# Scattering the experts' results in three one-pass products of high and low parts, with one buffer pair for y

## The chip, the cores and the metric

The kernel runs on one core of one Trainium2 chip. The metric is the device time of one launch in microseconds (us), the median of the runs shown. Five engines work side by side and meet only through semaphores: TensorE (PE in the profile, with its weight loads as PEld), VectorE (DVE), ScalarE (ACT), GpSimd (POOL) and SyncE (SP), which here issues nearly all of the DMA transfers.

## The reference

256 tokens of width 1024 pass through two residual layers. Layer 0 mixes the tokens with chunked band attention and multi-scale pooling, layer 1 with a spatial gating unit and stick-breaking attention. Each mixer is followed by the mixture of experts, which is the part that the change touches: a top-1 group of 4, then the top 2 of 8 SwiGLU experts in it.

```python
for g in range(N_GROUPS):
    hid = jax.nn.silu(jnp.einsum('nd,edf->nef', xt, w_gate[g])) * \
        jnp.einsum('nd,edf->nef', xt, w_up[g])
    hid = hid * combine[:, g, :, None].astype(hid.dtype)
    out = out + jnp.einsum('nef,efd->nd', hid, w_down[g],
                           preferred_element_type=jnp.float32)
...
h = h + hierarchical_moe(rms_norm(h, ffn_norm[layer]), ...)
```

All inputs and the output are float32, 1 MB of activations and about 229 MB of weights.

## The kernel before

**The weights are one stream.** All weights are cut into 218 chunks of 128 x 2048 floats (1 MB) in the order in which they are used: chunks 0 to 11 are the mixer of layer 0, 12 to 107 its experts, 108 to 121 the mixer of layer 1 (`PROJ1` = 108 is its first), 122 to 217 its experts. SP issues the transfers in that order, one or two chunks each, into 25 places in the on-chip memory. A place is refilled when TensorE has used the chunk in it (`place_free`, which waits on `w_used` for mixer chunks and on `moe_used` for experts' chunks). Chunk 108 comes in two pieces, and each has its own semaphore.

**The mixers** multiply in three one-pass products each: ScalarE rounds a chunk to its high part (`split_hi`, line 315), VectorE takes the rest as the low part (`split_lo`, line 324), and TensorE does high x high, high x low and low x high (`three`, lines 332 to 334).

**The experts** are computed four at a time, eight such groups (`QUADS`) in a layer, q = 0 to 7. A group has 8 gate-and-up chunks (k = 0 to 7) and 4 down chunks (i = 0 to 3, each for a quarter of the output's columns). TensorE's order in `experts_pe` is: gate and up products (`gate_up_pe`, line 1433), in between the scale of the rows (`row_scale_pe`) and the turning of the token selection (`turn_pick_pe`), then the gather of the next group's tokens (`gather_pe`, line 1412), then `down_pe` (line 1461) for the four quarters, with `scatter_pe` in between. The scatter brings the 128 expert rows back to their tokens: quarter i of the result, y, is multiplied by `pickT`, the weighted selection, and accumulates in bank 4 + i over all eight groups. It is one fp32 product for each of the two token tiles, and the trace shows each of them as two matmul records of 256 columns (line 1489).

Before the change ScalarE copies each quarter from its bank to y (line 1581), y has two buffers (quarter i goes to buffer i % 2), and a scatter waits for its copy (`y_ready`). Scatters 0 and 1 of a group run between its down products; scatters 2 and 3 run in the next group after its gate-and-up chunk k = 1. In the last group of layer 0 scatter 2 stands ahead of the last down product and scatter 3 after it.

**At the end of layer 0** the residual is added quarter by quarter (`h_dve`, line 1591), TensorE turns each finished quarter (`turn_pe`, line 422), ScalarE and VectorE make the high and low parts of the turned activations (`turned_hi`, line 446; `turned_lo`, line 453) and of chunk 108 (lines 315 and 324), and the mixer of layer 1 begins (`odd_pe`, first product on line 332). ScalarE's program has, in this order: the copies of y for quarters 0, 1 and 2, `turned_hi` of the first quarter, the rounding of the first piece of chunk 108, then the copy of y for quarter 3.

**Ahead of the last group** of either layer (`SPILL_AT` = 7) TensorE, ScalarE and VectorE load a flag and jump over the code for experts with more than 32 tokens (`spill_pe`, branch on line 1642). With these inputs it is always skipped.

```python
for q in range(QUADS):
    if q == SPILL_AT:
        spill_pe(pe, layer)
    for k in range(GU_CHUNKS):
        gate_up_pe(pe, layer, q, k)
        ...
        if k == 1 and q:
            scatter_pe(pe, layer, q - 1, 2)
            scatter_pe(pe, layer, q - 1, 3)
```

## Time and profile before

| | |
|---|---|
| three runs | 582.52, 582.98, 584.12 us; median 582.98 us |
| the profiled execution | a span of 582.6 us from its first to its last instruction |
| busy in it | PE 536.5 us (92%), PEld 337.7, DVE 186.2, ACT 179.0, POOL 19.4 |
| DMA | 234.66 MB, 403 GB/s over the span |
| TensorE's mean granted clock | 0.979 of full speed |

A PE that is busy for 92% of the span isn't thereby the limit: it is busy for other reasons in the mixers than with the experts. The stretches have to be looked at one by one. The profiled execution lies 0.4 us under the median of the runs and 0.1 us over the fastest.

### The profile page before, as it was taken

What the parts mean: (1) busy time and instruction counts of PE and PEld (TensorE: products, weight loads), DVE (VectorE), ACT (ScalarE), POOL (GpSimd) and SP (SyncE); (2) the same over time, 40 slices, a digit from 0 to 9 for tenths busy, and PEclk for the clock granted to TensorE, in tenths of its full rate; (3) what the DMA queues carried; (4) which work ended last, traced back from release to release, by engine and by line L of the source; (5) the groups of instructions that cost most, each with busy time, mean ns of one, the idle gap of its engine ahead of it and who ended that gap; (6) DMA issues with size and microseconds to landing.
All of it is one profiled execution on the core that took longest, in us unless ns stands there. A gap on an engine that the chain in (4) does not pass through costs nothing.

```text
span 582.6 us, 9409 instructions
## 1 busy us (share of the span) xinstructions
PE 536.5 (92%) x3980; PEld 337.7 (58%) x3980; DVE 186.2 (32%) x315; ACT 179.0 (31%) x339; POOL 19.4 (3%) x38
## 2 busy tenths in 40 slices
PE   8999999999999997787899999999999999995776
PEld 6878787555545544252588878875555455451423
DVE  4897845311101101010474476453111011010102
ACT  5655825111011111010484797351110111110101
POOL 1017000000000000000000000000000000000000
PEclk9999999999999999897999999999999999999979
DMA  8999999999999999999999995698999999999995
GB/s 285 426 428 417 422 420 419 401 425 430 426 422 430 424 427 427 426 428 415 425 422 427 419 391 202 261 422 343 427 429 429 426 425 427 427 425 426 428 416 213
DMA packets 24530, 234.66 MB, mean 403 GB/s; under 512 B 2720, under 2 KB 3872, under 8 KB 6176
## 3 DMA queue, kind: packets, MB, share of 16 engines
q1 hardware_dynamic: 23824, 231.83, 95.5%
q0 software_dynamic: 656, 2.14, 0.9%
q8 instruction: 35, 0.57, 0.4%
q14 instruction: 15, 0.12, 0.1%
HBM read 232.91 MB, written 1.05 MB: 402 GB/s over the span
## 4 chain that ended last, share of the span: by engine, by line
PE 66%; DMA 25%; ACT 4%; DVE 3%; issue 2%; SPq 1%; another core or an unknown queue 0%; ACTq 0%
DMA raw<-stream 25%; PE psum L1433 15%; PE psum L1412 7%; PE psum L1489 7%; PE psum L332 7%; PE psum L333 7%; PE psum L334 7%; PE psum L1461 7%; PE psum L1504 1%; PE psum L638 1%; ACT whi L315 1%; PE psum L1470 1%; ACT hid L1574 1%; PE psum L1253 1%; DVE pb L668 1%
## 5 line engine op out<-in xcount | busy, mean ns | idle before, releaser
L1433 PE MATMUL psum<-raw,x 128*32 128x512 f32 x688 | 91.1, 638 | 24.5 <-issue 12.3
L324 DVE TENSOR_TENSOR raw_lo<-raw,whi 128x1024 fp32r<-128x1024 f32 (+1 forms) x54 | 64.1, 1209 | 31.4 <-ACT whi L315 31.3
L1489 PE MATMUL psum<-y,pickT 128*128 128x256 f32 x256 | 69.5, 404 | 0.0
L1412 PEld LDWEIGHTS psum<-pick,h 128*128 128x128 f32 x512 | 59.0, 193 | 17.1 <-issue 14.8
L1384 DVE TENSOR_TENSOR pick<-pick,lists 128x256 f32<-128x256 f32 x16 | 6.8, 425 | 181.1 <-PE psum L1504 181.1
L1489 PEld LDWEIGHTS psum<-y,pickT 128*128 128x128 f32 x256 | 45.6, 194 | 31.9 <-issue 27.5
L1412 PE MATMUL psum<-pick,h 128*128 128x128 f32 x512 | 62.8, 280 | 1.0 <-DVE pick L1376 1.0
L315 ACT CAST whi<-raw 128x1024 fp32r<-128x1024 f32 (+1 forms) x54 | 53.5, 1015 | 29.4 <-PE psum L334 25.0
L332 PE MATMUL psum<-whi,hnT_hi 128*128 128x512 f32 x144 | 57.3, 398 | 1.7 <-DVE raw_lo L324 1.7
L333 PE MATMUL psum<-whi,hnT_lo 128*128 128x512 f32 x144 | 57.0, 396 | 0.0
L1433 PEld LDWEIGHTS psum<-raw,x 128*32 128x32 f32 x688 | 20.0, 113 | 63.7 <-issue 52.8
L334 PE MATMUL psum<-raw_lo,hnT_hi 128*128 128x512 f32 x144 | 56.7, 394 | 0.0
L1461 PE MATMUL psum<-raw,hid 128*32 128x256 f32 x768 | 48.6, 383 | 6.5 <-ACT hid L1574 6.0
L1581 ACT COPY y<-psum 128x256 f32<-128x256 f32 x64 | 23.8, 372 | 81.3 <-PE psum L1461 81.3
L1433 PE MATMUL psum<-late,x 128*32 128x512 f32 x320 | 40.9, 599 | 2.6 <-DMA late<-stream 2.6
L1461 PEld LDWEIGHTS psum<-raw,hid 128*32 128x32 f32 x768 | 21.7, 109 | 27.0 <-ACT hid L1574 9.1
L1424 DVE TENSOR_TENSOR x<-psum,cst 128x512 f32<-128x512 f32 (+2 forms) x38 | 23.1, 608 | 40.5 <-PE psum L1412 40.3
L1561 ACT COPY rowscale<-psum 128x1 f32<-128x1 f32 x16 | 2.5, 159 | 102.4 <-PE psum L1504 102.4
L332 PEld LDWEIGHTS psum<-whi,hnT_hi 128*128 128x128 f32 x144 | 27.1, 188 | 10.0 <-issue 3.0
L334 PEld LDWEIGHTS psum<-raw_lo,hnT_hi 128*128 128x128 f32 x144 | 27.0, 187 | 5.9
L333 PEld LDWEIGHTS psum<-whi,hnT_lo 128*128 128x128 f32 x144 | 27.1, 188 | 5.7
L1602 DVE SCALAR_TENSOR_TENSOR hid<-psum,rowscale,hid 128x256 f32<-128x256 f32 x16 | 7.7, 484 | 56.5 <-ACT hid L1568 56.5
(226 smaller groups left out, 518.4 us busy)
## 6 DMA issues: line engine op xcount, KB each, us to landing
raw<-stream SPq DMA_DIRECT2D x55, 2048.0 KB, 34.5
raw<-stream SPq DMA_DIRECT2D x47, 1024.0 KB, 13.3
late<-stream SPq DMA_DIRECT2D x17, 2048.0 KB, 31.8
late<-stream SPq DMA_DIRECT2D x22, 1024.0 KB, 13.0
raw<-stream SPq DMA_DIRECT2D x4, 512.0 KB, 20.7
late_alone<-stream SPq DMA_DIRECT2D x2, 1024.0 KB, 9.8
xT<-x_turned SPq DMA_DIRECT2D x4, 256.0 KB, 6.0
raw<-stream SPq DMA_DIRECT2D x4, 256.0 KB, 5.4
```

The lines of the kernel that those rows point to most:

```text
L315: nc.scalar.copy(whi[:, n % SPLIT, cols], chunk(c)[:, cols]).then_inc(hi_done, 1)
L324: nc.vector.tensor_tensor(raw_lo[PLACE[c].place][:, cols], chunk(c)[:, cols], whi[:, n % SPLIT, cols].bitcast(F32), ALU.subtract).then_inc ...
L332: nc.tensor.matmul(out_ap, hi, w_hi, start=first, stop=False)
L333: nc.tensor.matmul(out_ap, lo, w_hi, start=False, stop=False)
L334: return nc.tensor.matmul(out_ap, hi, w_lo, start=False, stop=last)
L1412: mm = nc.tensor.matmul(psum[:, b, (k - ks[0]) * P:(k - ks[0] + 1) * P], h[:, t, k * P:(k + 1) * P], pick[:, t, :], start=(t == 0), stop=( ...
L1424: nc.vector.tensor_tensor(x[:, ks[0]:ks[0] + len(ks), :], bank(b, len(ks) * P).rearrange("p (k s) -> p k s", k=len(ks)), cst[:, n:n + len( ...
L1433: nc.tensor.matmul(psum[rows, b, :], lhs[:, rows], chunk(c)[:, e * W4:(e + 1) * W4], start=start, stop=stop).then_inc(moe_used, 1)
L1461: mm = nc.tensor.matmul(psum[rows, 2 + i % 2, 0:QUARTER], hidT[:, j, rows], chunk(c)[:, cols:cols + QUARTER], start=(j == 0), stop=(j == 1))
L1489: nc.tensor.matmul(psum[:, 4 + i, t * QUARTER:(t + 1) * QUARTER], pickT[:, t * P:(t + 1) * P], y[:, i % 2, :], start=(q == 0 and t == 0), ...
L1581: nc.scalar.copy(y[:, i % 2, :], bank(2 + i % 2, QUARTER)).then_inc(m.y_ready, 1)
L1602: nc.vector.scalar_tensor_tensor(hid[:], psum[:, 0, FF:2 * FF], rowscale[:], hid[:], ALU.mult, ALU.mult).then_inc(m.hid_ready, 1)
```

## The change

`pickT` and y are each kept as a high part, which is rounded to the one-pass format (F32R), and a low part, the rest. A scatter becomes three one-pass products for each token tile: high x high, low x high, high x low. ScalarE makes the high parts with the copies that it did anyway; VectorE makes the low parts with a new subtraction from the same bank (`pickT_lo_dve` once and `y_lo_dve` four times in a group). What waited for `y_ready` or `pickT_ready` now waits for the low part. y's memory holds one pair, so the copy of a quarter waits for the scatter of the quarter before it; only the last group of a layer has a second pair, in memory that its gather no longer needs. Scatter 2 of a group moves to the very start of the next group, ahead of the spill branch; scatter 3 stays after k = 1. In the last group VectorE's additions to h stand between the subtractions: y_lo 0, y_lo 1, h 0, y_lo 2, h 1, y_lo 3, h 2. The tile of zeros and the spill flags move into other tiles.

```diff
         def odd_act(act):
+            act.wait_ge(m.scattered, 2 * DOWN_CHUNKS * QUADS - 2)
             turned_hi(act, 2, hnT_hi1, (1,))
...
-        x, y = at("x", [P, KD, P], 0), at("y", [P, 2, QUARTER], 4)
+        y = [(at(f"y_hi{n}", [P, QUARTER], kib, F32R), at(f"y_lo{n}", [P, QUARTER], kib + 1, F32R))
+             for n, kib in enumerate((4, 2))]
+
+        def y_parts(q, i):
+            return y[int(q == QUADS - 1 and i % 2 == 0)]
...
         def scatter_pe(pe, layer, q, i):
-            pe.wait_ge(m.pickT_ready, no(layer, q) + 1)
-            pe.wait_ge(m.y_ready, DOWN_CHUNKS * no(layer, q) + i + 1)
+            pe.wait_ge(m.pickT_lo_ready, no(layer, q) + 1)
+            pe.wait_ge(m.y_lo_ready, DOWN_CHUNKS * no(layer, q) + i + 1)
...
-                nc.tensor.matmul(psum[:, 4 + i, t * QUARTER:(t + 1) * QUARTER], pickT[:, t * P:(t + 1) * P], y[:, i % 2, :],
-                                 start=(q == 0 and t == 0), stop=(q == QUADS - 1), skip_group_check=True
-                                 ).then_inc(m.scattered, 1)
+            y_hi, y_lo = y_parts(q, i)
...
+                nc.tensor.matmul(dst, pickT_hi[:, tokens], y_hi[:], start=(q == 0 and t == 0), stop=False,
+                                 skip_group_check=True)
+                nc.tensor.matmul(dst, pickT_lo[:, tokens], y_hi[:], start=False, stop=False, skip_group_check=True)
+                nc.tensor.matmul(dst, pickT_hi[:, tokens], y_lo[:], start=False, stop=(q == QUADS - 1),
+                                 skip_group_check=True).then_inc(m.scattered, 1)
...
             for q in range(QUADS):
+                if q:
+                    scatter_pe(pe, layer, q - 1, 2)
                 if q == SPILL_AT:
                     spill_pe(pe, layer)
...
                     if k == 1 and q:
-                        scatter_pe(pe, layer, q - 1, 2)
                         scatter_pe(pe, layer, q - 1, 3)
...
+        def pickT_lo_dve(dve, layer, q):
+            dve.wait_ge(m.pickT_hi_ready, no(layer, q) + 1)
+            nc.vector.tensor_tensor(pickT_lo[:], psum[:, 1, 0:S], pickT_hi[:].bitcast(F32), ALU.subtract
+                                    ).then_inc(m.pickT_lo_ready, 1)
+
+        def y_lo_dve(dve, layer, q, i):
+
+            y_hi, y_lo = y_parts(q, i)
+            dve.wait_ge(m.y_hi_ready, DOWN_CHUNKS * no(layer, q) + i + 1)
+            nc.vector.tensor_tensor(y_lo[:], bank(2 + i % 2, QUARTER), y_hi[:].bitcast(F32), ALU.subtract
+                                    ).then_inc(m.y_lo_ready, 1)
...
                 for i in range(DOWN_CHUNKS):
                     act.wait_ge(moe_used, EACH * (c + GU_CHUNKS + i + 1))
-                    if i >= 2:
-
-                        act.wait_ge(m.scattered, 2 * DOWN_CHUNKS * no(layer, q) + 2 * (i - 1))
-                    nc.scalar.copy(y[:, i % 2, :], bank(2 + i % 2, QUARTER)).then_inc(m.y_ready, 1)
+                    in_use = 2 * DOWN_CHUNKS * no(layer, q) + 2 * (i if q < QUADS - 1 else max(i - 1, 0))
+                    if in_use:
+
+                        act.wait_ge(m.scattered, in_use)
+                    nc.scalar.copy(y_parts(q, i)[0][:], bank(2 + i % 2, QUARTER)).then_inc(m.y_hi_ready, 1)
...
                 if q < QUADS - 1:
                     x_dve(dve, layer, q + 1)
-
-            h_dve(dve, layer, range(3 if layer == 0 else 4))
+                for i in range(DOWN_CHUNKS):
+                    y_lo_dve(dve, layer, q, i)
+                    if q == QUADS - 1 and i:
+                        h_dve(dve, layer, (i - 1,))
+
+            if layer == 1:
+                h_dve(dve, layer, (3,))
```

**Where instructions stand now.** On VectorE, at the end of layer 0's experts and the start of layer 1's mixer, the program before has these rows (pick is the weighting of the selection, hid the gate times up, h the residual, hnT_lo and raw_lo the low parts for the mixer):

```order
L1384 TENSOR_TENSOR pick<-pick,lists 128x256
L1602 SCALAR_TENSOR_TENSOR hid<-psum,rowscale,hid 128x256
L1591 TENSOR_TENSOR h<-psum,h 128x2x256 x3
L453 SCALAR_TENSOR_TENSOR hnT_lo_107<-psum,cst,hnT_hi_106 128x256 x2
L324 TENSOR_TENSOR raw_lo_49<-raw_65,whi 128x1024
L1591 TENSOR_TENSOR h<-psum,h 128x2x256
```

and the changed one these:

```order
L1633 SCALAR_TENSOR_TENSOR hid<-psum,rowscale,hid 128x256
L1578 TENSOR_TENSOR y_lo_133<-psum,y_hi_132 128x256
L1578 TENSOR_TENSOR y_lo_131<-psum,y_hi_130 128x256
L1620 TENSOR_TENSOR h<-psum,h 128x2x256
L1578 TENSOR_TENSOR y_lo_133<-psum,y_hi_132 128x256
L1620 TENSOR_TENSOR h<-psum,h 128x2x256
L1578 TENSOR_TENSOR y_lo_131<-psum,y_hi_130 128x256
L1620 TENSOR_TENSOR h<-psum,h 128x2x256
L455 SCALAR_TENSOR_TENSOR hnT_lo_106<-psum,cst,hnT_hi_105 128x256 x2
L326 TENSOR_TENSOR raw_lo_49<-raw_65,whi 128x1024
```

The third addition to h, and with it everything for the mixer, now stands behind the subtraction for y's last quarter.

On ScalarE, at the same place, the program before has (whi is the high part of a weight chunk, raw_65 holds chunk 108):

```order
L1581 COPY y<-psum 128x256 x3
L446 ACTIVATE hnT_hi_106<-psum,cst 128x256 x2
L315 CAST whi<-raw_65 128x1024
L1581 COPY y<-psum 128x256
L446 ACTIVATE hnT_hi_106<-psum,cst 128x256 x2
```

and the changed one:

```order
L1610 CAST y_hi_132<-psum 128x256
L1610 CAST y_hi_130<-psum 128x256
L1610 CAST y_hi_132<-psum 128x256
L448 ACTIVATE hnT_hi_105<-psum,cst 128x256 x2
L317 CAST whi<-raw_65 128x1024
L1610 CAST y_hi_130<-psum 128x256
L448 ACTIVATE hnT_hi_105<-psum,cst 128x256 x2
```

The order is the same, and the copies fill two buffers in turn.

On TensorE, at the end of group 6 of layer 0, the program before has (from the second scatter to the branch over the spill code):

```order
L1489 MATMUL psum<-y,pickT 128x256 x2
L1461 MATMUL psum<-raw_67,hid 32x256 x8
L1619 TENSOR_LOAD spill
L1619 ISA x2
L1642 COMPARE_AND_BRANCH
```

and the changed one (from the last down product on):

```order
L1472 MATMUL psum<-raw_67,hid 32x256 x8
L1502 MATMUL psum<-y_hi_130,pickT_hi 128x256
L1504 MATMUL psum<-y_hi_130,pickT_lo 128x256
L1505 MATMUL psum<-y_lo_131,pickT_hi 128x256
L1502 MATMUL psum<-y_hi_130,pickT_hi 128x256
L1504 MATMUL psum<-y_hi_130,pickT_lo 128x256
L1505 MATMUL psum<-y_lo_131,pickT_hi 128x256
L1657 TENSOR_LOAD stat
L1657 ISA x2
L1680 COMPARE_AND_BRANCH
```

A scatter of six products has come between the last down product and the load of the flag.

## Rows read from the trace of the kernel before

**Rows 1.** The page's first line

```profile
span 582.6 us, 9409 instructions
```

**Rows 2.** Engines' busy time by stretch; the last columns: granted clock, DMA share, GB/s

```profile
197.00:286.00 89.00, 72.90 (x624) 37.74 (x617) 9.36 (x17) 10.58 (x30) 0.00 (x0) 0.92 1.01 424
351.00:358.00 7.00, 7.00 (x34) 5.80 (x33) 2.87 (x4) 5.41 (x5) 0.00 (x0) 1.00 0.05 19
397.00:571.00 174.00, 154.61 (x1370) 80.58 (x1372) 22.49 (x47) 22.61 (x61) 0.00 (x0) 0.97 1.01 424
```

**Rows 3.** Waits of SP's queue: us in total, times, longest

```profile
SPq L276 <- PE psum L334: 131.9, 26, 11.9
```

**Rows 4.** The chain that ended last, its end: start us, us, what

```profile
488.86 87.32 DMA raw<-stream x2
576.32 1.07 PE psum L1461 x16
577.39 1.94 PE psum L1489 x8
579.35 0.69 DVE h L1591
```

**Rows 5.** The chain followed back from 172 us, a group of layer 0

```profile
160.69 1.93 PE psum L1461 x32
162.62 1.06 PE psum L1489 x4
163.68 1.00 PE psum L1461 x16
...
168.46 1.93 PE psum L1489 x8
```

**Rows 6.** Groups of instructions by line and shape: busy us, mean ns of one

```profile
L1581 ACT COPY y<-psum 128x256 f32<-128x256 f32 x64 | 23.8, 372 | 81.3 <-PE psum L1461 81.3
...
L1424 DVE TENSOR_TENSOR x<-psum,cst 128x256 f32<-128x256 f32 x6 | 2.5, 425 | 12.7 <-PE psum L1412 12.7
```

**Rows 7.** TensorE in order of time, layer 1's mixer: start us, us, instruction

```profile
362.81 0.28 PE L966 MATMUL psum<-stick_hi,ones 128*128 128x256 f32 x1
362.93 0.40 PE L964 MATMUL psum<-stick_hi,tri 128*128 128x512 f32 x1
```

**Rows 8.** The branch over the spill code, both layers: ns min/median/max, first and last start

```profile
L1642 PEldq COMPARE_BRANCH  x2: 6032/6221/6410, 259.6 to 550.3; - x2
```

**Rows 9.** The chain around it in layer 0, groups 6 and 7

```profile
266.16 3.64 PE psum L1433 x16
269.80 2.09 PE psum L1489 x8
```

**Rows 10.** The transfer of chunk 108's first piece: issue (start in us), then us to landing

```profile
L265 SPq DMA_DIRECT2D raw<-stream x1: 4226/4226/4226, 250.6 to 250.6; - x1
...
DMA to landing us min/median/max: 35.7/35.7/35.7
```

**Rows 11.** ScalarE in order of time, end of layer 0

```profile
286.71 1.04 ACT L315 CAST whi<-raw 128x1024 fp32r<-128x1024 f32 x1
287.95 0.37 ACT L1581 COPY y<-psum 128x256 f32<-128x256 f32 x1 [0.20 <-PE psum L1461]
```

**Rows 12.** VectorE there

```profile
286.85 0.69 DVE L1591 TENSOR_TENSOR h<-psum,h 128x512 f32<-128x512 f32 x1 [0.61 <-PE psum L1489]
287.45 0.87 DVE L453 SCALAR_TENSOR_TENSOR hnT_lo<-psum,cst,hnT_hi 128x256 fp32r<-128x256 f32 x2
288.24 1.22 DVE L324 TENSOR_TENSOR raw_lo<-raw,whi 128x1024 fp32r<-128x1024 f32 x1
```

**Rows 13.** TensorE there

```profile
280.45 1.93 PE L1461 MATMUL psum<-raw,hid 128*32 128x256 f32 x32 [0.46 <-ACT hid L1574]
...
286.74 1.07 PE L1461 MATMUL psum<-late,hid 128*32 128x256 f32 x16
...
289.60 0.47 PE L332 MATMUL psum<-whi,hnT_hi 128*128 128x512 f32 x1
```

More of the change, by code:

```diff
@@ L197, in hybrid_kernel @@
         cst = fixed("cst", [P, C_N])
-        stat = fixed("stat", [P, 176])
-        zeros = fixed("zeros", [P, P], F32R)
-        spill = fixed("spill", [P, 2], I32)
+        stat = fixed("stat", [P, 168])
+        pickT_lo = fixed("pickT_lo", [P, S], F32R)
+        zeros = pickT_lo[:, 0:P]
+        spill = stat[:, 164:166].bitcast(I32)
         arena = taken[0]
@@ L363, in keep_warm_pe @@
             for _ in range(n):
-                nc.tensor.matmul(bank(3), zeros[:], zeros[:].unsqueeze(1).to_broadcast([P, 4, P]), start=True, stop=True, skip_group_check=True)
+                nc.tensor.matmul(bank(3), zeros, zeros.unsqueeze(1).to_broadcast([P, 4, P]), start=True, stop=True, skip_group_check=True)
         ssq, ss, rms, rstd = stat[:, 0:4], stat[:, 4:6], stat[:, 6:8], stat[:, 160:162]
@@ L1222, in hybrid_kernel @@
                  "pick_begun", "pick_ready", "pickw_ready", "gathered", "x_ready", "gate_ready", "hid_ready", "hid_turned",
-                 "hidT_ready", "pickT_turned", "pickT_ready", "y_ready", "scattered", "h_added")
-        spill_sems = [sems(f"spill{i}", "h_turned", "hgT_ready", "landed", "gu_done", "gate_ready", "hid_ready",
-                           "hid_turned", "hidT_ready", "y_done") for i in range(2)]
+                 "hidT_ready", "pickT_turned", "pickT_hi_ready", "pickT_lo_ready", "y_hi_ready", "y_lo_ready", "scattered",
+                 "h_added")
+        spill_sems = [sems(f"spill{i}", "turned", "copied", "landed", "gu_done", "gate_ready", "hid_ready",
+                           "y_done") for i in range(2)]
         def moe_pool_loads(pool, layer):
@@ L1550, in pickT_act @@
                 act.wait_ge(m.scattered, 2 * DOWN_CHUNKS * no(layer, q))
-            nc.scalar.copy(pickT[:], psum[:, 1, 0:S]).then_inc(m.pickT_ready, 1)
+            nc.scalar.copy(pickT_hi[:], psum[:, 1, 0:S]).then_inc(m.pickT_hi_ready, 1)
+        def pickT_lo_dve(dve, layer, q):
[7 more added lines that the diff above has]
+                                    ).then_inc(m.y_lo_ready, 1)
         def experts_act(act, layer):
@@ L1600, in experts_dve @@
                     pick_dve(dve, layer, q + 1)
+                if q:
+                    pickT_lo_dve(dve, layer, q)
                 dve.wait_ge(m.gate_ready, no(layer, q) + 1)
```

36 lines of the change are left out of this document (20 added, 16 removed).

## The prediction

> **What bounds the kernel now.** I read the profile by stretches first, because its totals mislead: TensorE is the busiest engine, yet with the experts it mostly waits for weights. The profiled span is 582.6 us [rows 1], 0.4 us under the median of the three runs (582.98), so I work out differences in the trace and add them to that median.
>
> The table by stretch shows the transfers at a share of 1.01 and 424 GB/s through the later experts of layer 0 and again from 397 to 571 us, with TensorE busy for 72.90 of 89 us in the first of them [rows 2]. There the stream of weights sets the time, and a cheaper TensorE instruction only lengthens a wait. Between them lies the mixer of layer 1, where it is the other way round: from 351 to 358 us TensorE is busy for 7.00 of 7.00 us and the transfers stand at 19 GB/s [rows 2], since all 25 places are full and SP's queue waits for TensorE to finish mixer chunks, 131.9 us in all [rows 3]. So the time is a sum of three parts: the stream up to the first chunks of layer 1's mixer; TensorE's way through that mixer until places come free and the stream runs again; the stream to its end plus a tail. The chain shows the last part: 87.32 us of transfer, the last down product at 576.32 us, two scatters of 1.94 us, an addition at 579.35 us [rows 4]. A change with the experts can move the end in two places only: the moment at which layer 1's mixer starts, which shifts all that comes behind it one to one, and the tail.
>
> **A scatter's price.** Now a scatter is four records in 1.06 us, two in a row take 1.93 us; a down product is 1.00 us, the first two together 1.93 us [rows 5]. New are six one-pass products of 256 columns, each with other weights. The mixer has just this shape: line 966's product of 256 one-pass columns is followed by the next one's start, with other weights, 0.12 us later [rows 7]. Six are 0.72 us; I add 0.1 us for the first load and take s = 0.8 us. The lower bound is 0.72 us; the upper one is a load that is never hidden, a second 0.12 us each, 1.44 us. Rows 7 are the very form, so I stay near the low end.
>
> A rule speaks against it. The Trainium skill ("TensorE: Matmul & The Clock Gate", Part 3, The mechanism) says that a weight load overlaps a running matmul only when it goes to another row group, and these products all use the full array. By it every product would pay its load too; by row 7's pitch it doesn't. What that would do is rival C.
>
> **The price of one y pair.** A y copy starts 1.21 us after its down product (286.74 to 287.95 us) [rows 11, 13] and takes 0.37 us [rows 6]. The subtraction is new; its nearest row is VectorE's 128 x 256 operation from PSUM, 0.43 us [rows 6], with 0.05 us (an estimate from the gaps between the rows) on either side. So the low part of y 0 is there 1.21 + 0.37 + 0.05 + 0.43 + 0.05 = 2.1 us after the first down product starts, and the first two down products last 1.93 us: TensorE waits 0.17 us. Quarters 1 and 2 start their copy when the scatter before is done: 0.1 + 0.37 + 0.05 + 0.43 + 0.05 = 1.0 us, as long as the down product that runs meanwhile, so no wait. In a usual group the four scatters cost 0.17 + 4 x 0.8 = 3.4 us, now 1.06 + 1.06 + 1.93 = 4.05 us: TensorE gains about 0.65 us in each of 14 groups, in stretches where it waits for the stream anyway or runs ahead of it. Where it is ahead, the places it frees earlier don't matter, as the stream is already at its full rate. Worth nothing. The low part of pickT (0.43 us once a group) has the last three gate-and-up chunks as cover; without them it would cost its 0.43 us.
>
> **The start of layer 1's mixer.** TensorE's path there begins with the late landing of group 6's weights; from then on it is paced by itself.
>
> Group 6 today: from the first down product to the last one's start 1.93 + 1.06 + 1.00 + 1.06 = 5.05 us; the flag is loaded and the branch issued behind it. After: to the moved scatter's start 1.93 + 0.17 + 0.8 + 1.0 + 0.8 + 1.0 = 5.7 us, and the flag now waits for y's third low part. The branch stalls TensorE for 6.03 to 6.41 us [rows 8] and that stays. So group 7 begins 0.65 us later than at 266.16 us. Behind k = 1 one scatter stands instead of two (2.09 us [rows 9] becomes 0.8): 1.3 us won, 0.65 us net. Down products start at 279.8 instead of 280.45 us. The last one stands today 6.29 us behind that (286.74) [rows 13], with three scatters in between; after, each is 0.2 us cheaper (1.0 to 0.8) and one wait of 0.17 us is new, so 6.29 - 0.6 + 0.17 = 5.9 us behind, at 285.7 us. TensorE is 1 us early.
>
> That is lost on the two engines behind it. ScalarE's program has the rounding of chunk 108's first piece ahead of y's last copy. That piece lands at 250.6 + 35.7 = 286.3 us [rows 10], by the stream alone; rounding takes 1.04 us [rows 11], so the last copy starts at 287.4 us, though its product was ready (285.7 + 1.21 = 286.9 us). It ends at 287.75, its subtraction at 288.2 us. Now VectorE: today the third addition starts at 286.85 us, the activations' low part at 287.45, the weights' low part at 288.24 us, the mixer's first product at 289.60 us [rows 12, 13], 2.75 us after the addition. In the changed program that addition stands behind the last subtraction, so it starts at 288.1 to 288.2 us, and the mixer at 290.8 to 290.95 us. That is **1.3 us later**. What is late next: the fourth addition and the low parts of the second piece, which follow on VectorE while TensorE works through the first piece's twelve products, as today; no further loss. All of the mixer, the release of its places and the stream behind them move by the same 1.3 us.
>
> **The tail.** After the last down product, at 576.32 us, today two scatters run to 579.33 us [rows 4]. After: copy, subtraction and hand-overs 2.1 us, then one scatter of 0.8 us: 579.2 us, and the fourth addition starts by 579.3 us. Gain 0.1 us.
>
> **Sum:** +1.3 - 0.1 = +1.2 us, 582.98 + 1.2 = **584.2 us**. By its own bounds: with the mixer's start 0.9 us (all hand-overs short) to 2 us later (the scatter at 1.0 us, hand-overs long), 583.8 to 584.9 us.
>
> **The rivals.**
> A. The scatter's saving reaches the end. 64 scatters x 0.2 to 0.3 us would be 13 to 19 us, about 566 us. For it: TensorE is 92% busy. Against: the flat 424 GB/s [rows 2].
> B. The mixer starts when TensorE gets there, 0.9 us earlier: 582.1 us. For it: today the scatters end just as the mixer begins. The limit is chunk 108's first piece, 286.3 + 1.04 + 1.22 us and hand-overs = 288.7 us. Against: the order on VectorE, which is fixed. It holds if the last copy of y didn't wait for the rounding.
> C. (other side) Weight loads aren't hidden. At the bound of 1.44 us a scatter, group 6 loses another 1.3 us ahead of its third scatter, group 7 wins only 0.65 us behind k = 1 instead of 1.3, and then pays 0.64 us more for each of three scatters. The last down product is ready 3.9 us later than I have it, 3.4 us beyond the slack of 0.5 us: 587.6 us. Against: rows 7.
> D. (other side) The branch over the spill code stalls longer in layer 0. I have TensorE's path 0.5 us ahead of ScalarE's (286.9 to 287.4); from 0.5 us on, each further microsecond of stall is one of the total, and a shorter stall gains nothing. It differs by 0.4 us between the layers already [rows 8], and the code around it changes length. At 1.5 us more: 585.2 us. The Trainium skill ("Runtime: NRT & Kernel Launch", Instruction fetch mechanics) says that a taken branch out of the fetched pages waits for a transfer of the target; two stalls of 6 us beside a full stream agree, and would vary with it.
>
> **How the numbers follow.** The three runs spread over 1.6 us, so about 0.3% (1.75 us) is what can be told from no change: 581.2 to 584.7 us. The sum holds with 0.57, of which 0.1 lies over 584.7; B 0.12; D 0.2, of which 0.14 lies over; C 0.04; A 0.02; the rest (0.05) is split. Faster: 0.05; slower: 0.1 + 0.14 + 0.04 + 0.02 = 0.3; same: 0.65. The likeliest is the sum, 584.2 us. The range takes in B (582.1, a little above it) and most of D: 582.4 to 586.0 us.
>
> **What the profile after would show.** Right: a scatter's six products in 0.7 to 0.8 us; groups of layer 0 that run ahead of the stream 0.6 to 0.7 us shorter than today; transfers flat at 424 GB/s in the same stretches; the first product of layer 1's mixer near 290.9 us with VectorE's third addition, behind the last subtraction, near 288.2 us; the same shift at the last transfer's landing; the tail unchanged. Wrong: a mixer that starts before 289.6 us, a pitch near 0.24 us in the scatters, a y copy that starts ahead of chunk 108's rounding, or a stall at the branch beyond 7 us.

## The result, and the profile after

The changed kernel takes 587.29 us (median of 6 runs, 585.95 to 588.48), the kernel before, run beside it, 583.27 us (6 runs, 582.52 to 584.34). The ratio is 1.0068 [1.0052, 1.0083]: 4 us slower (0.68%), where I had forecast 1.2 us and a range up to 586.0. Run again, the ratio was 1.0057 [1.0035, 1.0078], 3.3 us.

Every run of these two kernels lies about 1.7 us above its profiled span (the profiled execution after: span 584.4, own time 586.11 us). So the profiled execution before, with its span of 582.6 us, was one of the longer ones and not, as I wrote, 0.4 us under the median.

The first profile of the changed kernel, engines by stretch (busy time, then granted clock, DMA share, GB/s), against [rows 1, 2]; the second and the third stretch are read 2 us later, as layer 1 begins later:

```profile
span 584.4 us, 9777 instructions
```

```profile
197.00:286.00 89.00, 71.50 (x666) 38.09 (x659) 17.36 (x36) 10.76 (x30) 0.00 (x0) 0.94 1.01 423
353.00:360.00 7.00, 7.00 (x34) 5.75 (x33) 2.87 (x4) 5.41 (x5) 0.00 (x0) 1.00 0.02 7
399.00:573.00 174.00, 153.29 (x1427) 82.30 (x1429) 37.68 (x83) 22.60 (x61) 0.00 (x0) 0.97 1.01 423
```

The stream is as full as before (423 GB/s for 424 in both long stretches), TensorE is busy for a little less of it (71.50 us for 72.90), and SP's queue waits the same 131.9 us for the mixer's places [rows 3]:

```profile
SPq L278 <- PE psum L336: 131.9, 26, 13.3
```

A scatter on TensorE (start, duration, instruction; in brackets the wait and who ended it), against [rows 5]:

```profile
255.61 0.36 PE L1502 MATMUL psum<-y_hi,pickT_hi 128*128 128x256 f32 x1 [0.26 <-DVE y_lo L1578]
255.80 0.28 PE L1504 MATMUL psum<-y_hi,pickT_lo 128*128 128x256 f32 x1
255.92 0.28 PE L1505 MATMUL psum<-y_lo,pickT_hi 128*128 128x256 f32 x1
256.04 0.28 PE L1502 MATMUL psum<-y_hi,pickT_hi 128*128 128x256 f32 x1
256.16 0.28 PE L1504 MATMUL psum<-y_hi,pickT_lo 128*128 128x256 f32 x1
256.28 0.28 PE L1505 MATMUL psum<-y_lo,pickT_hi 128*128 128x256 f32 x1
256.49 1.07 PE L1472 MATMUL psum<-raw,hid 128*32 128x256 f32 x16
```

From the first product to the next down product it is 0.88 us. The products start 0.12 us apart (0.19 behind the first), though each has other weights than the one before it.

A whole group that neither waits for weights nor runs at the lower clock, from its first down product to the next group's chunk k = 2 (TensorE before, then after):

```profile
160.69 1.93 PE L1461 MATMUL psum<-raw,hid 128*32 128x256 f32 x32 [0.46 <-ACT hid L1574]
...
170.32 1.06 PE L1433 MATMUL psum<-late,x 128*32 128x512 f32 x8
```

```profile
161.74 1.93 PE L1472 MATMUL psum<-raw,hid 128*32 128x256 f32 x32 [0.46 <-ACT hid L1602]
163.93 0.36 PE L1502 MATMUL psum<-y_hi,pickT_hi 128*128 128x256 f32 x1 [0.26 <-DVE y_lo L1578]
...
166.82 1.07 PE L1472 MATMUL psum<-raw,hid 128*32 128x256 f32 x16
167.96 0.35 PE L1502 MATMUL psum<-y_hi,pickT_hi 128*128 128x256 f32 x1
...
171.60 0.64 PE L1444 MATMUL psum<-late,x 128*32 128x512 f32 x4
```

It was 9.63 us and is 9.86, so the group became 0.23 us longer, where the prediction has it 0.6 to 0.7 us shorter. All such groups agree, ten in a profile before and eight after. The four scatters fell from 4.05 to 3.54 us, but the three stretches from a down product to what follows it rose from 1.86, 1.00 and 0.89 us to 2.19, 1.14 and 1.14: TensorE waits there for the low part of a quarter, and the copies of quarters 1 and 2 can't start until the scatter before has freed the one pair of y.

The start of layer 1's mixer, TensorE, ScalarE and VectorE in turn, against [rows 11 to 13]:

```profile
286.40 1.07 PE L1472 MATMUL psum<-late,hid 128*32 128x256 f32 x16
287.40 0.66 PE L424 MATMUL psum<-cst,h 128*128 128x128 f32 x4
289.42 0.66 PE L424 MATMUL psum<-cst,h 128*128 128x128 f32 x4 [1.36 <-DVE h L1620]
...
291.43 0.47 PE L334 MATMUL psum<-whi,hnT_hi 128*128 128x512 f32 x1 [0.63 <-DVE raw_lo L326]
```

```profile
287.00 1.04 ACT L317 CAST whi<-raw 128x1024 fp32r<-128x1024 f32 x1 [0.36 <-DMA raw<-stream]
287.95 0.36 ACT L1610 CAST y_hi<-psum 128x256 fp32r<-128x256 f32 x1
```

```profile
288.35 0.42 DVE L1578 TENSOR_TENSOR y_lo<-psum,y_hi 128x256 fp32r<-128x256 f32 x1 [2.29 <-ACT y_hi L1610]
288.69 0.68 DVE L1620 TENSOR_TENSOR h<-psum,h 128x512 f32<-128x512 f32 x1
289.29 0.87 DVE L455 SCALAR_TENSOR_TENSOR hnT_lo<-psum,cst,hnT_hi 128x256 fp32r<-128x256 f32 x2
290.07 1.22 DVE L326 TENSOR_TENSOR raw_lo<-raw,whi 128x1024 fp32r<-128x1024 f32 x1
```

Before, TensorE went from the last down product (286.74) to the mixer (289.60) without waiting for VectorE, which had done its third addition meanwhile. Now that addition comes behind y's last copy and subtraction, TensorE waits 1.36 us for it and 0.63 us for what follows it, and the mixer starts at 291.43 us, 1.83 us later. From here on "the way" is the time from layer 0's last down product to the mixer's first product: 2.86 us before, 5.03 us after.

### The profile page after: what moved, and what is told of

The parts are those of the page before. It is cut to its first block, busy times and chain, and to the rows that moved or that the text cites. A ratio compares the mean times of both kernels' runs of the same rounds, so it can differ in the third digit from the quotient of the medians.

```text
span 584.4 us, 9777 instructions
## 1 busy us (share of the span) xinstructions
PE 531.2 (91%) x4108; PEld 340.1 (58%) x4108; DVE 220.0 (38%) x395; ACT 179.1 (31%) x339; POOL 18.5 (3%) x38
## 3 DMA queue, kind: packets, MB, share of 16 engines
HBM read 232.91 MB, written 1.05 MB: 400 GB/s over the span
## 4 chain that ended last, share of the span: by engine, by line
PE 56%; DMA 32%; DVE 4%; ACT 4%; issue 2%; SPq 1%; ACTq 0%
DMA raw<-stream 32%; PE psum L1444 13%; PE psum L1423 7%; PE psum L334 6%; PE psum L335 6%; PE psum L336 6%; PE psum L1472 5%; PE psum L1502 3%; PE psum L1504 1%; PE psum L1505 1%; PE psum L1519 1%; PE psum L640 1%; ACT whi L317 1%; PE psum L1264 1%; PE psum L1481 1%
## 5 line engine op out<-in xcount | busy, mean ns | idle before, releaser
L1578 DVE TENSOR_TENSOR y_lo<-psum,y_hi 128x256 fp32r<-128x256 f32 x64 | 27.2, 425 | 100.5 <-ACT y_hi L1610 100.5
L1610 ACT CAST y_hi<-psum 128x256 fp32r<-128x256 f32 x64 | 23.8, 372 | 96.4 <-PE psum L1505 69.3
L1444 PEld LDWEIGHTS psum<-raw,x 128*32 128x32 f32 x688 | 18.8, 112 | 57.7 <-issue 46.4
L1502 PEld LDWEIGHTS psum<-y_hi,pickT_hi 128*128 128x128 f32 x128 | 24.1, 188 | 40.1 <-issue 40.1
L1502 PE MATMUL psum<-y_hi,pickT_hi 128*128 128x256 f32 x128 | 41.6, 325 | 5.8 <-DVE y_lo L1578 3.7
L1504 PE MATMUL psum<-y_hi,pickT_lo 128*128 128x256 f32 x128 | 36.0, 282 | 0.0
L1505 PE MATMUL psum<-y_lo,pickT_hi 128*128 128x256 f32 x128 | 35.9, 280 | 0.0
```

The source lines that it names most:

```text
L1444: nc.tensor.matmul(psum[rows, b, :], lhs[:, rows], chunk(c)[:, e * W4:(e + 1) * W4], start=start, stop=stop).then_inc(moe_used, 1)
L1502: nc.tensor.matmul(dst, pickT_hi[:, tokens], y_hi[:], start=(q == 0 and t == 0), stop=False, skip_group_check=True)
L1504: nc.tensor.matmul(dst, pickT_lo[:, tokens], y_hi[:], start=False, stop=False, skip_group_check=True)
L1505: nc.tensor.matmul(dst, pickT_hi[:, tokens], y_lo[:], start=False, stop=(q == QUADS - 1), skip_group_check=True).then_inc(m.scattered, 1)
L1578: nc.vector.tensor_tensor(y_lo[:], bank(2 + i % 2, QUARTER), y_hi[:].bitcast(F32), ALU.subtract).then_inc(m.y_lo_ready, 1)
```

## The experiments

### The same two kernels again: what repeats and what is spread

The two kernels unchanged, for three more profiles of each.

> The changed kernel once more, for a second profile of it. Its first profiled execution (span 584.4 us) is among the two shortest of six; the others lie up to 2.3 us above it. Order theory (the mixer of layer 1 starts later because of the order on ScalarE and VectorE, everything behind shifts): the mixer's first product lies near 291.4 us again, the span follows it one to one, and a longer execution has it later by as much as it is longer. Rival 1, the stream: the first piece of chunk 108 lands later than 287 us by as much as the span is longer. Rival 2, TensorE's way through groups 6 and 7 (branch stall, half clock): the last down product of layer 0 starts later than 286.4 us, with the piece landed on time. Rival 3: the extra lies behind the mixer's start, in its products or in layer 1's experts. The median is expected at 587.3, between 586.5 and 588.

> The kernel before once more, for a second profile of it: how much the landing of chunk 108's first piece, the branch stall and the mixer's start (286.26, 6.41 and 289.60 us in the first) vary without any change. If the stream varies by itself, the piece's landing moves by 0.5 us or more and the span with it; if not, all three lie within 0.3 us.

> A third profile of the changed kernel. Clock theory, second form: an execution of 587 us or more has the clock at half within 280 to 296 us, at the end of layer 0 or the start of the mixer; one near 586 has it only before 270 us, or for less than 2 us of what TensorE does there. Rival: an execution of 587 us or more with the clock at full from 271 to 300 us.

> A third profile of the kernel before. Late-TensorE theory: in the timed executions of the kernel before TensorE reaches the last down product of layer 0 earlier than in those of the changed kernel, as the code for many tokens costs the changed kernel 1.9 us and the kernel before 0.2 us; an execution of the kernel before near its median of 583.5 us has that product at 285.6 to 286.2 us, where three profiles of the changed kernel have 286.40, 287.22 and 287.47 us. Rival: it is spread alike in both (286.0 to 287.5 us), and what differs is only the way from there to the mixer's first product, 2.86 us before and 4.70 to 5.03 us after.

> A fourth profile of the kernel before, for the same two theories: the last down product at 285.6 to 286.2 us for an execution near 583.5 us, or alike in both kernels. In both, 2.86 us from there to the mixer's first product, unless chunk 108 lands less than 0.5 us ahead of that down product.

> A fourth profile of the changed kernel. Late-TensorE theory: the last down product at 287.2 us or later when the execution takes 587 us, 4.7 us ahead of the mixer's first product. Rival: it lies at 286.0 to 286.6 us in an execution near 587 us, and the time is lost behind the mixer's start.

Read from the eight profiles, in us (the last down product is that of layer 0, the mixer that of layer 1; the tail is from the last landing of the stream to the end of the span):

| profile | span | chunk 108's first piece landed | last down product | mixer's first product | the way between the two | tail |
|---|---|---|---|---|---|---|
| before, first | 582.6 | 286.26 | 286.74 | 289.60 | 2.86 | 6.4 |
| before, second | 583.1 | 286.66 | 287.02 | 289.88 | 2.86 | 6.5 |
| before, third | 581.5 | 286.26 | 285.50 | 288.74 | 3.24 | 6.4 |
| before, fourth | 582.3 | 286.69 | 286.42 | 289.27 | 2.85 | 6.4 |
| after, first | 584.4 | 286.97 | 286.40 | 291.43 | 5.03 | 6.5 |
| after, second | 584.1 | 286.93 | 287.22 | 291.92 | 4.70 | 6.5 |
| after, third | 585.2 | 286.63 | 287.47 | 292.17 | 4.70 | 6.5 |
| after, fourth | 586.3 | 286.24 | 287.31 | 292.01 | 4.70 | 7.5 |

The means of the spans differ by 2.63 us (582.38 and 585.00). At the mixer's start the difference is already 2.51: **1.83 us** on the way from the last down product (2.95 and 4.78) and **0.68 us** because that product comes later (286.42 and 287.10). The landing differs by 0.2 us. The tail adds 0.3, nearly all in one execution, and between the mixer's start and the last landing it is 0.2 us less, with a spread of its own (286.3 to 286.7 us before, 285.7 to 286.8 after).

So of the expectation for after_again the mixer's place holds roughly (291.92 us), but the span didn't follow it one to one: it was 0.3 us shorter with a mixer 0.5 us later. Of the rivals it was TensorE's way, not the stream, that moved the mixer: in the second profile the clock was at half from 280.9 to 284.3 us. The landing varies by 0.4 us without any change. The late-TensorE theory has about its value for the third profile before and the fourth after (287.31 us, 4.70 us ahead of the mixer); the fourth before, 286.42 us, lies outside the range that the theory gave. The third profile after (586.87 us) has the clock at full from 274 to 296 us, which speaks for the rival of the clock theory.

In the third profile of the changed kernel ScalarE isn't behind the rounding any more; y's last copy waits for TensorE, and the rest follows as in the first (ScalarE, then VectorE):

```profile
287.58 1.04 ACT L317 CAST whi<-raw 128x1024 fp32r<-128x1024 f32 x1
288.68 0.37 ACT L1610 CAST y_hi<-psum 128x256 fp32r<-128x256 f32 x1
```

```profile
289.08 0.42 DVE L1578 TENSOR_TENSOR y_lo<-psum,y_hi 128x256 fp32r<-128x256 f32 x1 [1.98 <-ACT y_hi L1610]
289.43 0.68 DVE L1620 TENSOR_TENSOR h<-psum,h 128x512 f32<-128x512 f32 x1
```

### The order on VectorE

The addition alone moved ahead (h2_first), and with it the low part of the first turned quarter (lo_first):

```diff
+                    if layer == 0 and q == QUADS - 1:
+                        h_dve(dve, layer, ((), (0,), (1, 2), ())[i])
+                        if i == 2:                                          # lo_first only
+                            turned_lo(dve, 2, hnT_hi1, hnT_lo1, (0,))       # and not in odd_dve
-                    if q == QUADS - 1 and i:
+                    elif q == QUADS - 1 and i:
                         h_dve(dve, layer, (i - 1,))
```

> The changed kernel with VectorE's third addition of layer 0 ahead of the subtraction for y's last quarter; nothing else. Order theory: the addition (0.69 us) leaves the chain from y's last copy to the mixer's first product, which becomes copy, subtraction, low part of the activations, low part of chunk 108: the first product 0.6 to 0.7 us earlier than in the changed kernel, 290.7 to 290.9 us, and the median 586.6 where the changed one is 587.3. Rival (the mixer starts late because the first piece of chunk 108 lands late, or TensorE gets there late): the order doesn't matter, the same median within 0.2 us.

> The changed kernel with VectorE's third addition and the low part of the first turned quarter ahead of the subtraction for y's last quarter of layer 0, so that only the subtraction and the low part of chunk 108's first piece stand behind y's last copy. Order theory: the mixer's first product follows the end of that copy by 0.05 + 0.42 + 1.22 + 0.1 = 1.8 us where the kernel with the addition alone moved needs 2.5 (287.30 to 289.82 us), another 0.7 us off: median 585.0 where that one has 585.7 and the changed kernel 587. Rival (what remains lies with TensorE or the stream): the same 585.7 within 0.3 us.

h2_first: 585.72 us, 1.0044 [1.0029, 1.0059] of the kernel before. lo_first: 584.89 us, 1.0028 [1.0015, 1.0041]. In us over the kernel before, that is 2.6 [1.7, 3.4] and 1.6 [0.9, 2.4], where the changed kernel has 3.3 to 4.0. Each step goes the way that the order theory had it, by 0.8 to 1.4 and by 0.9 us for the 0.6 to 0.7 expected; the intervals of neighbours overlap, so only the two steps together are clear of the noise. The way is 4.25 us in the one and 3.32 in the other. VectorE in lo_first, and TensorE behind it:

```profile
287.01 0.87 DVE L455 SCALAR_TENSOR_TENSOR hnT_lo<-psum,cst,hnT_hi 128x256 fp32r<-128x256 f32 x2
287.92 0.42 DVE L1577 TENSOR_TENSOR y_lo<-psum,y_hi 128x256 fp32r<-128x256 f32 x1
288.26 1.22 DVE L326 TENSOR_TENSOR raw_lo<-raw,whi 128x1024 fp32r<-128x1024 f32 x1
```

```profile
286.30 1.07 PE L1471 MATMUL psum<-late,hid 128*32 128x256 f32 x16
287.30 1.09 PE L424 MATMUL psum<-cst,h 128*128 128x128 f32 x8
289.62 0.47 PE L334 MATMUL psum<-whi,hnT_hi 128*128 128x512 f32 x1 [0.19 <-DVE raw_lo L326]
```

The opposite test puts the order alone into the kernel before:

```diff
                 dve.wait_ge(m.scattered, 2 * DOWN_CHUNKS * no(layer, QUADS - 1) + 2 * i + 2)
+                if (layer, i) == (0, 2):
+                    dve.wait_ge(m.y_ready, DOWN_CHUNKS * QUADS)
```

> The kernel before with one wait more: VectorE's third addition of layer 0 also waits for the copy of y's last quarter, so that it stands behind that copy as in the changed kernel (there is no subtraction here). Order theory: from the last down product to the mixer's first product it takes 1.2 + 0.4 for the copy, then 0.05 + 0.60 + 0.78 + 1.22 + 0.1 on VectorE, 4.3 us where the kernel before needs 2.86; the mixer starts 1.4 us later and the median is 584.6 to 585.0 where the kernel before has 583.5. If a start so much later costs more than itself (the whole 3.5 us of the change come from the order), it is 586 or more. Rival (the order is harmless where TensorE brings its scatters): 583.5 within 0.4 us.

585.17 us (584.6 to 585.0 expected), 1.0033 [1.0020, 1.0046]; the way is 4.44 us (286.20 to 290.64), 4.3 expected:

```profile
287.89 0.69 DVE L1593 TENSOR_TENSOR h<-psum,h 128x512 f32<-128x512 f32 x1 [2.19 <-ACT y L1581]
288.50 0.87 DVE L453 SCALAR_TENSOR_TENSOR hnT_lo<-psum,cst,hnT_hi 128x256 fp32r<-128x256 f32 x2
289.28 1.22 DVE L324 TENSOR_TENSOR raw_lo<-raw,whi 128x1024 fp32r<-128x1024 f32 x1
```

So the order by itself costs 1.9 us [1.2, 2.7], about half of what the change costs, without any change to the scatters.

The third variant moves y's last quarter bodily into the mixer:

```diff
-                scatter_pe(pe, layer, QUADS - 1, 3)          # layer 0
             odd_block(0, (0,), (0,))
-            turn_pe(pe, m.h_added, QUARTERS_ADDED, (3,))
+            scatter_pe(pe, 0, QUADS - 1, 3)
             odd_block(0, (0,), (1,))
+            turn_pe(pe, m.h_added, QUARTERS_ADDED, (3,))
...
             split_lo(dve, PROJ1, (0,))
-            h_dve(dve, 0, (3,))
+            y_lo_dve(dve, 0, QUADS - 1, 3)
             turned_lo(dve, 2, hnT_hi1, hnT_lo1, (1,))
             split_lo(dve, PROJ1, (1,))
+            h_dve(dve, 0, (3,))
...
+                    if (layer, q, i) == (0, QUADS - 1, 3):       # the third addition comes at once
+                        h_dve(dve, layer, (2,))
+                        continue
```

> The changed kernel with the whole end of y's last quarter moved into the mixer of layer 1: VectorE's subtraction behind the low part of chunk 108's first piece, TensorE's last scatter behind that piece's twelve products, the fourth addition and the turning of the fourth quarter behind the second piece. Order theory: the mixer now starts by the landing of the piece alone: landing 286.3 to 287.0, rounding 1.04, subtraction 1.22, hand-overs: first product at 288.8 to 289.5 us, 1.9 to 2.6 us earlier than in the changed kernel, median 584.7 to 585.4 if all of it reaches the end. If the order is the whole loss of 4 us, the median falls to 583.3 or below. Rival (the loss lies in the stream or in TensorE's way to the mixer or behind it): it stays above 586.5.

It came out no better than the changed kernel: 588.08 us, 1.0075 [1.0055, 1.0095]. The mixer does start 2.48 us after the landing, as expected, though the piece landed later in this execution than I had allowed for (287.84 us, first product 290.32). But I had overlooked that ScalarE waits for all scatters ahead of the third turned quarter. It stands still for 3.23 us, its roundings come late, and TensorE waits 11 us on for what is made from them (ScalarE, then TensorE):

```profile
294.09 0.84 ACT L448 ACTIVATE hnT_hi<-psum,cst 128x256 fp32r<-128x256 f32 x2 [3.23 <-PE psum L1507]
```

```profile
305.07 0.50 PE L334 MATMUL psum<-whi,hnT_hi 128*128 128x512 f32 x1 [1.71 <-DVE raw_lo L326]
```

From the mixer's first product to the last landing it is 288.9 us here, 285.7 to 286.8 in the changed kernel, which has no such wait at this place. An earlier first product is worth something only if the engines that feed the products behind it aren't held up for it.

### TensorE's way to the mixer

The code for many tokens left out of the changed kernel, of the kernel before, and of lo_first, in all three in this way (with these inputs it is always skipped):

```diff
-                if q == SPILL_AT:
-                    spill_pe(pe, layer)        # likewise ScalarE, VectorE and SP
```

> The changed kernel without the code for experts with more than 32 tokens, on all engines and in both layers (it is left out; with these inputs it is always skipped). TensorE no longer stalls for 6.0 to 7.5 us ahead of the last group. Stall theory (rival D of the prediction: TensorE's way through groups 6 and 7 sets the mixer's start): the last group is then paced by the landing of its weights, the mixer starts 0.4 us earlier by way of y's last copy in executions like the first profile and up to 1.5 us earlier in those where TensorE is late, and the median falls towards that of its pair, the kernel before without the same code. Order and stream theory: the mixer starts by the landing of chunk 108 and by the order on VectorE, as now, and the median stays at 586.5 to 587.

> The kernel before without the code for experts with more than 32 tokens (left out on all engines and in both layers). Its mixer starts by scatter 3 behind y's last copy and the two halves of chunk 108's rounding, so it should lie near the kernel before, 583.0 to 583.5 us. Stall theory: the difference to its pair shrinks from 3.6 us to about 1.3 us. Order and stream theory: it stays at 3 us or more.

> The same order on VectorE, and the code for experts with more than 32 tokens left out on all engines. Each of the two alone took 2.1 to 2.3 us off the changed kernel. If the mixer's start is the later of two things, TensorE's way there with the branch and the chain over VectorE, both together take off at most what the landing of chunk 108 allows: rounding and subtraction behind a landing at 284.8 to 286.3 us give a first product at 287.4 to 288.9 us, and a median of 583.0 to 583.8, the kernel before within 0.4 us (583.5; without the same code 583.3). If the scatters cost something else besides (the stream, layer 1, the tail), it stays at 584.5 or above.

| | with the branch | without it |
|---|---|---|
| kernel before | 1 | 1.0000 [0.9985, 1.0015] |
| changed kernel | 1.0068 and 1.0057 | 1.0024 [1.0010, 1.0039] |
| changed, low part first on VectorE | 1.0028 [1.0015, 1.0041] | 1.0001 [0.9987, 1.0015] |

Without the stall the change costs 1.4 us [0.6, 2.3] over the kernel before, 1.7 us by the medians over its own pair (585.04 and 583.30 us; both lists of twelve runs are spread over 4 to 5 us, so by my estimate this is known to about 1 us). 0.3 us of the 1.7 lie outside the profiled span: runs of the changed kernel without the code take 2.0 to 2.2 us more than their spans, those of the kernel before without it 1.7 to 1.8. What is left fits the order's price, as the way in that profile is 4.70 us again. With the order mended and no stall no cost can be told, within 0.9 us: the scatters, the one pair of y and the new instructions have no larger price of their own elsewhere. The difference to the pair went from 3.5 to 1.7 us where the stall theory said 1.3 and the other 3 or more, so the runs favour the stall theory. In the kernel before, no cost of the branch can be told (within 0.9 us): without it TensorE waits in the last group for the weights instead (TensorE of that profile):

```profile
264.13 1.07 PE L1433 MATMUL psum<-raw,x 128*32 128x512 f32 x8 [0.95 <-DMA raw<-stream]
269.11 1.93 PE L1433 MATMUL psum<-raw,x 128*32 128x512 f32 x8 [2.39 <-DMA raw<-stream]
273.93 2.58 PE L1433 MATMUL psum<-raw,x 128*32 128x512 f32 x16 [0.39 <-DMA raw<-stream]
```

The stream is the next bound there, and a quicker TensorE wins nothing there.

Where TensorE loses its time shows in the third profiles. The branch, in nanoseconds (shortest, median, longest of both layers), before and after:

```profile
L1642 PEldq COMPARE_BRANCH  x2: 6068/6136/6204, 258.4 to 548.6; - x2
```

```profile
L1680 PEldq COMPARE_BRANCH  x2: 6332/6380/6428, 260.8 to 553.5; - x2
```

In layer 0 the stalls are the same in all eight (6.07 to 6.41 us before, 6.08 to 6.43 after, both 6.3 on the mean), but after, they begin later: from group 6's first down product to the branch it is 5.87 us in the third profile before and 7.10 after. TensorE idles through the stall, the granted clock falls to the lower level of 1.2 GHz in it, and the first products of group 7 run at that level, later in time after than before (before, then after, engines by stretch, columns as above):

```profile
266.00:270.00 4.00, 4.00 (x18) 1.78 (x11) 0.00 (x0) 0.00 (x0) 0.00 (x0) 0.60 0.98 408
270.00:274.00 4.00, 4.00 (x33) 1.35 (x31) 0.42 (x1) 0.16 (x1) 0.00 (x0) 1.00 0.99 418
```

```profile
266.00:270.00 4.00, 2.58 (x15) 0.68 (x16) 0.00 (x0) 0.00 (x0) 0.00 (x0) 0.50 1.02 434
270.00:274.00 4.00, 4.00 (x25) 1.87 (x17) 0.00 (x0) 0.00 (x0) 0.00 (x0) 0.64 0.95 393
```

At the lower level the one scatter behind k = 1 takes 1.58 us (270.99 to 272.57) instead of the 0.91 of the first profile (270.31 to 271.22). The clock stays there for 6.8 us in all four profiles before and in the first two after, for 10.2 us in the third and the fourth after; why, no run shows.

### The clock as the cause of the rest

Products that nobody reads, in TensorE's waits of the last group (filled: eight ahead of the turning of hid and three behind it), in the changed kernel with nine and five more ahead of the mixer (bridged), and the first eleven in lo_first (lo_first_filled):

```diff
+                if (layer, q) == (0, QUADS - 1):
+                    fill_pe(pe, layer, q, 8)
                 turn_hid_pe(pe, layer, q)
+                if (layer, q) == (0, QUADS - 1):
+                    fill_pe(pe, layer, q, 3)
...
+            for n in range(count):                              # fill_pe
+                nc.tensor.matmul(bank(3, QUARTER), pickT_hi[:, 0:P], pickT_hi[:], start=True, stop=True,
+                                 skip_group_check=True)
```

> The changed kernel with eleven products that nobody reads on TensorE in the last group of layer 0: eight between the last gate-and-up chunk and the turning of hid, where TensorE waits 1.19 us, and three behind the turning, where it waits 0.46 us. They cover waits only. Clock theory: in the second profile of the changed kernel the granted clock falls to half from 280.6 to 284.2 us, which brings the last down product 0.8 us later than in the first profile (287.22 against 286.40 us) though its group began 1.3 us earlier; if waits ahead of it make it fall, and this is what most timed executions have, the half clock there is gone and the median falls by 0.5 to 1.5 us, to 585.5 to 586.5. Rival (the clock there doesn't set the mixer's start): the same 587 within 0.3 us, or later by the products' time.

> The changed kernel with products that nobody reads in all of TensorE's waits of the last group of layer 0 and ahead of the mixer: the eleven of the run before, nine more while it waits for VectorE's third addition (1.36 us in the first profile) and five while it waits for the low part of chunk 108's first piece (0.63 us). The orders on ScalarE and VectorE are as in the changed kernel, so the mixer's first product stays near 291.2 us. Clock theory, second form: the kernel with the first eleven alone has the granted clock at half from 290.5 to 295 us, right behind those two waits and inside the mixer, where TensorE is the limit; its first chunk was done 1.4 us later than in the first profile of the changed kernel although the mixer began 0.3 us earlier. If this is what lengthens most timed executions, closing the waits brings the median to 585.5 to 586.2, that of the profiled executions. Rival: the same 587 within 0.4 us.

> The kernel with VectorE's addition and the low part of the activations ahead of the last subtraction (584.9 us), and the eleven products in the waits of the last group. Nothing then keeps TensorE waiting for more than 0.3 us between group 7's start and the mixer. Clock theory, second form: a fall of the clock at 280 us, which makes TensorE late for the mixer, goes away; median 584.0 to 584.5, not told for sure from the kernel before (583.5). Rival: 584.9 within 0.4 us.

Filled took 587.22 us, 1.0057 [1.0040, 1.0074]; bridged 586.62, 1.0053 [1.0035, 1.0071]; lo_first_filled 585.64, 1.0034 [1.0021, 1.0048], where lo_first had 1.0028. No gain can be told in any of them, so a fall of the clock at 280 to 296 us is not shown to be what makes most executions long, and the third and fourth profiles of the changed kernel have it at full there. That such a fall costs when it comes is seen in filled: the clock went to half behind the waits of 1.36 and 0.64 us there, inside the mixer, and SP's first refill came 7.76 us after the mixer's start (291.12 to 298.88) instead of 6.29 (291.43 to 297.72 in the first profile after):

```profile
290.00:292.00 2.00, 1.36 (x7) 1.09 (x6) 2.00 (x4) 1.49 (x3) 0.00 (x0) 0.74 0.99 418
292.00:294.00 2.00, 2.00 (x6) 1.52 (x6) 2.00 (x4) 1.23 (x2) 0.00 (x0) 0.50 0.96 410
```

## Why the prediction was wrong

Step by step:

- **The frame held.** The stream is flat before and after, a change with the experts reaches the end through the mixer's start and the tail, and behind that start the shift is passed on whole in the mean: from the mixer's first product to the last landing it is 286.5 us before and 286.3 after, on the mean of four.
- **The scatter** was put at 0.8 us and is 0.88; its loads are hidden. Rival C is out, and that its 587.6 us lies beside the measured 587.3 is chance. What the Trainium skill ("TensorE: Matmul & The Clock Gate", Part 3, The mechanism) says in one of its lines, that a weight load overlaps a running matmul only with another row group, isn't borne out by these full-array loads: products 0.12 us apart.
- **The order on VectorE** was right: from the third addition to the mixer 2.74 us (288.69 to 291.43), forecast 2.75. Undone, the time falls; put into the kernel before, it rises by 1.9 us, about half of the loss.
- **ScalarE's rounding ahead of y's last copy** set the moment in the first profile, 0.55 us later than forecast because chunk 108's first piece landed at 286.97 us instead of 286.3. In the other three it is TensorE that comes last.
- **The step that failed is "TensorE is 1 us early".** It rests on the price of one y pair. The waits for y's low part were put at 0.17, 0 and 0 us in a usual group, and TensorE was to gain 0.65 us. It loses 0.23: the scatters save 0.51 us instead of 0.85, and the stretches behind the down products grow by 0.33, 0.14 and 0.25 us. In usual groups that is worth nothing to the total, as said; in groups 6 and 7 it isn't. There I had +0.65 us up to group 7's start, -1.3 behind k = 1 and -0.4 in the last group's down products and scatters. The rows have +1.23 where no weights are waited for (5.87 and 7.10 us from group 6's first down product to the branch), -1.05 on the mean of four (5.92 us from group 7's first product to k = 2 before, 4.87 after; the scatter is partly paid at half clock) and about +0.1 (15.32 and 15.40 us from k = 2 to the last down product). That is +0.3 instead of -1.0.
- **That the path is "paced by itself"** from group 6 on holds in part: in two of the four executions before, TensorE waits there for weights again (1.86 and 0.51 us within group 6). In the mean the last down product comes 0.68 us later; the other 0.4 of it is when TensorE gets through group 6's weights, which land 0.5 us later in the mean (245.06 and 245.55 us). Whether the change does that, no run shows.
- **The tail** was put at -0.1. It is +0.1 in three profiles. In the fourth TensorE was 1.1 us behind the last landing (last down product at 579.88 us, landing 578.78). The stall of 7.28 us ahead of it in layer 1 doesn't settle why: the first profile has one of 7.47 us and no such lateness, and the changed kernel without the branch is 0.9 us late too (577.77 and 576.91). Of the twelve profiles of kernels with the new scatters three have a tail of 7.0 to 7.5 us, of the six with the old ones none.
- **The signs.** A stall beyond 7 us, which I had named as a sign of being wrong, did show, but in layer 1 (7.47 and 7.28 us), where the time doesn't follow it; in layer 0 of the changed kernel it stayed within 6.43.
- **The sum.** With these, mixer +2.5, tail +0.3 and -0.2 in between, the profiles give +2.6 us; I had +1.2. The ratios say 3.3 to 4.0. The other 1 us or so lies in which executions were profiled: the medians of the spans of all runs are 581.2 to 581.8 us before and 585.2 to 585.6 after; the four profiled ones have means of 582.4 and 585.0. In which stage the longer executions lose theirs isn't shown and stays open.

Rival B fell with the order. Rival D named the right place and the wrong reason: the stall in layer 0 isn't longer, it begins later, and where I gave TensorE a slack of 0.5 us it had 0.3 us in the first execution and none in the others, so that what I priced from a threshold on counts nearly from the start. The Trainium skill ("Runtime: NRT & Kernel Launch", Instruction fetch mechanics) says that a taken branch out of the fetched pages waits for a transfer of its target; the stalls, 5.97 to 7.57 us on TensorE, agree as far as they go. No run here changes the code's length around the branch alone.

No version tried beats the kernel before. The best that still does all of its work, lo_first, is 0.28% slower; with the branch gone as well, and with it the code for experts with more than 32 tokens, it is the same.

## What to carry to other kernels

Where a stream sets the time, look for the few places at which the engines hand over to a stage that they pace themselves, and write down for each the last event on every engine; an instruction put in front of that hand-over cost its full length here, however little it weighs in the totals. A product that is made cheaper by giving it a new producer on another engine has to be priced with the wait for that producer: here the scatters got 0.51 us cheaper in a group, and the group 0.23 us longer. A slack that is claimed from a path of 30 us with a stall in it needs more than one profile: here the end of that path differs by 1.5 us between executions of one kernel (285.50 to 287.02), more than the effect that was forecast. And a forecast that leans on two engines arriving nearly together should price the case that the other one is last.

## What the runs showed of the hardware

The branch over the skipped code costs TensorE 5.97 to 7.57 us beside a full stream (30 stalls in fifteen profiles; the DMA share over six of them is 1.01 to 1.03), and after it the first products run at the clock's lower level: 16 of 512 columns in 3.64 us (third profiles of both kernels), against 1.92 a little later. ScalarE's and VectorE's branches at the same place are 0.04 and 0.07 us. The Trainium skill ("Advanced Engine Details and Errata", Control Flow Timing) puts a compare-and-branch at about 108 ns; TensorE's is some sixty times that here.
